# Expert outputs of a mixture-of-experts layer: stored in sorted order and gathered at the end, in place of accumulating stores

**Profile.** One profiled execution on the slowest core, in us unless ns is written; L12 is line 12 of the kernel. 1 busy time (PEld: TensorE's weight loads), 2 busy tenths in 40 slices (PEclk: granted clock), 3 DMA queues, 4 the chain that ended last, 5 costly groups with the idle time before them and its releaser, 6 DMA issues.

```text
span 2883.7 us, 40108 instructions; the slowest of 8 cores (2847.7 to 2883.7 us)
## 1 busy us (share of the span) xinstructions
PE 2284.6 (79%) x12564; PEld 1172.3 (41%) x12564; DVE 1295.7 (45%) x2302; ACT 933.9 (32%) x1799; POOL 690.6 (24%) x725
## 2 busy tenths in 40 slices
PE   2678779989998977869989999946777677687675
PEld 1345434434445644534434443634333333333332
DVE  6576745444446676764543343674222222122221
ACT  3455543422225554563442222311211111121121
POOL 0120001011100102010101200012555555655554
PEclk9998889999998998989999999969988888798897
DMA  5999957568937599984516870627888797788787
GB/s 149 115 116 119 112 71 95 75 92 117 125 39 241 193 119 114 119 120 77 98 28 113 137 92 25 219 74 259 208 211 231 136 211 172 152 225 196 148 205 119
DMA packets 117787, 394.27 MB, mean 137 GB/s; under 512 B 23622, under 2 KB 24646, under 8 KB 112848
## 3 DMA queue, kind: packets, MB, share of 16 engines
q0 software_dynamic: 93408, 328.82, 66.6%
q1 hardware_dynamic: 24176, 62.89, 6.7%
HBM read 659.26 MB, written 175.64 MB: 290 GB/s over the span
## 4 chain that ended last, share of the span: by engine, by line
PE 51%; DMA 16%; issue 11%; DVE 11%; POOL 3%; ACT 3%; another core or an unknown queue 2%; POOLq 1%; DVEq 0%; ACTq 0%; SPq 0%
PE pf L391 37%; DMA out<-yt,rowi 13%; PE pb L391 7%; DMA wall<-wst,widx 3%; POOL out L1478 1%; POOLq L376 1%; PE pf L455 1%; POOL xg L1470 1%; DVE ycv L1113 1%; PE pf L476 1%; DVE rp L1048 1%; PE pf L611 1%; DVE qkb L1035 1%; ACT sqb L754 1%
## 5 line engine op out<-in xcount | busy, mean ns | idle before, releaser
L391 PE MATMUL pf<-wall,xgT 128*128 128x512 bf16 x1520 | 418.5, 425 | 180.7 <-DMA wall<-wst,widx 96.1
L1478 POOL DMA_INDIRECT out<-yt,rowi x190 | 303.9, 1599 | 300.1 <-DMA out<-yt,rowi 237.7
L391 PE MATMUL pf<-hT,wmg 128*128 128x512 bf16 x1536 | 345.6, 382 | 5.5 <-DVEq L376 5.5
L391 PEld LDWEIGHTS pf<-wall,xgT 128*128 128x128 bf16 x1520 | 154.9, 107 | 387.7 <-issue 276.7
L1330 DVE TENSOR_TENSOR actb<-pf,sa 128x512 bf16<-128x512 f32 x95 | 65.7, 691 | 521.4 <-PE pf L391 328.6
L876 ACT ACTIVATE sg<-pf 128x512 f32<-128x512 f32 x192 | 114.5, 597 | 412.9 <-PE pf L391 412.9
L391 PE MATMUL pf<-hT,wcv 128*128 128x512 bf16 x960 | 231.4, 395 | 2.2 <-DVE memT L978 2.2
L391 PE MATMUL pf<-wall,actT 128*128 128x512 bf16 x760 | 188.3, 392 | 52.0 <-ACT actT L927 43.1
L391 PEld LDWEIGHTS pf<-hT,wmg 128*128 128x128 bf16 x1536 | 151.0, 98 | 190.4 <-issue 11.8
L391 PE MATMUL pf<-wqkv,hT 128*128 128x512 bf16 x768 | 186.1, 401 | 25.1 <-POOLq L376 17.9
L921 ACT ACTIVATE sa<-pf 128x512 f32<-128x512 f32 x95 | 56.7, 597 | 349.6 <-PE pf L391 277.5
(11 more groups left out here) (233 smaller groups left out, 3671.4 us busy)
## 6 DMA issues: line engine op xcount, KB each, us to landing
wst<-w_exp POOLq DMA_DIRECT2D x192, 512.0 KB, 29.1
xres<-x SPq DMA_DIRECT2D x32, 512.0 KB, 4.2
out<-x1t SPq DMA_DIRECT2D x64, 256.0 KB, 2.5
wmg<-w_mg POOLq DMA_DIRECT2D x32, 384.0 KB, 7.1
wqkv<-w_qkv POOLq DMA_DIRECT2D x18, 512.0 KB, 10.3
wcv<-w_cv POOLq DMA_DIRECT2D x24, 384.0 KB, 6.0
xt<-x SPq DMA_DIRECT2D x16, 512.0 KB, 5.4
xn<-x SPq DMA_DIRECT2D x16, 512.0 KB, 6.0
```

The costliest lines, as they stand in the source:

```text
L391: ins = e.matmul(out, lhsT=lhs(k), rhs=rhs(k), start=k == 0, stop=k == nk - 1)
L1478: e.indirect_dma_start(out=OUT[h], out_offset=bass.IndirectOffsetOnAxis(ap=rowi[:, b:b + 1], axis=0), in_=yt[b % NY][:, h * 512:(h + 1) * ...
```

**Timings so far.**

- time, median of 3 runs: 2885.25 us (2872.57 to 3118.25)
- the profiled execution: its time: 2885.32 us
- the profiled execution: span of the slowest core: 2883.7 us (cores 2847.7 to 2883.7)
- TensorE matmuls busy: 2284.6 us, 79%
- VectorE, ScalarE, GpSimd busy: 1295.7 us, 933.9 us, 690.6 us
- chain that ended last: accumulating store: 13% of the span
- chain that ended last: weight load from memory: 3% of the span
- GpSimd idle before an accumulating store, for an earlier one: 237.7 us
- TensorE idle for a weight load: 96.1 us
- moved by DMA: 394.27 MB, mean 137 GB/s

**Reference program.**

```python
ids = g_idx * EXPERTS_PER_GROUP + e_idx          # (n, 2)
weights = pg_top * pe_top / jnp.sum(pe_top, axis=-1, keepdims=True)
...
def expert_block(args):
    tok, wt, ex = args
    xb = hf[tok]
    a = xb @ w_gate[ex]
    u = xb @ w_up[ex]
    y = (jax.nn.silu(a) * u) @ w_down[ex]
    return y * wt[:, None].astype(y.dtype)
...
out = jnp.zeros((n, d), h.dtype).at[row_tok].add(ys.reshape(n_rows, d).astype(h.dtype))
...
x = x + merged @ w_out[l]
h2 = _rmsnorm(x, g_ffn[l])
x = x + _hierarchical_moe(h2, ...)
```

**Patch.** Each block's result, not weighted, is stored as a plain 512 KB transfer by the SP queue to a buffer in device memory in which the rows stand in sorted order. The residual goes to a buffer of its own, and no longer to the output. After the last block, GpSimd issues for each of 32 tiles of 128 tokens a load of the residual and two indirect gathers of 128 rows of 4 KB from the sorted buffer, VectorE multiplies each by its weight and adds it to the residual, and ScalarE's queue stores the tile to the output. The table of row weights is dropped, the ring of result tiles grows from 4 to 6, and the output is one tensor in place of two halves.

```diff
-NY = 4
+NSUM = 6
+NY = 6
@@ scalar_program, experts
-                    e.wait_ge(s_add[0], 16 * (b - NY + 1))
-                e.activation(out=yt[b % NY][:, 0:512], in_=PF[2][:], func=AF.Copy, scale=roww[:, b:b + 1]).then_inc(s_yA, 1)
+                    e.wait_ge(s_ysc[b % NY], 16 * (b // NY))
+                e.activation(out=yt[b % NY][:, 0:512], in_=PF[2][:], func=AF.Copy).then_inc(s_yA, 1)
@@ scalar_program, after experts()
+        for i in range(2 * NT):
+            e.wait_ge(s_sum, 2 * (i + 1))
+            e.dma_start(out=OUT[i * 128:(i + 1) * 128, :], in_=sumX[i % NSUM][:]).then_inc(s_out[i % NSUM], 16)
@@ vector_program, block_tables
-                step(e.tensor_tensor(out=rh[:, :, 0, :], in0=along(blkno[:], bb), in1=over(hi64[:, k * 8:(k + 1) * 8], bb), op=ALU.is_equal))
-                step(e.tensor_tensor(out=rh[:, :, 1, :], in0=rh[:, :, 0, :], in1=over(wf[:, k * 8:(k + 1) * 8], bb), op=ALU.mult))
+                step(e.tensor_tensor(out=rh[:], in0=along(blkno[:], bb), in1=over(hi64[:, k * 8:(k + 1) * 8], bb), op=ALU.is_equal))
@@ vector_program
+        def sums():
+            for i in range(2 * NT):
+                q = i % NSUM
+                e.wait_ge(s_sl[q], 48 * (i // NSUM + 1))
+                for c in range(2):
+                    if c == 1:
+                        e.wait_ge(s_sum, 2 * i + 1)
+                    e.scalar_tensor_tensor(out=sumX[q][:], in0=sumY[q][:, c, :], scalar=wgt[:, i, c:c + 1], in1=sumX[q][:],
+                                           op0=ALU.mult, op1=ALU.add).then_inc(s_sum, 1)
@@ pool_program
-        def add_y(b, h):
-            e.wait_ge(s_yA if h == 0 else s_yD, b + 1)
-            if b >= 1:
-                e.wait_ge(s_add[h], 16 * b)
-            e.indirect_dma_start(out=OUT[h], out_offset=bass.IndirectOffsetOnAxis(ap=rowi[:, b:b + 1], axis=0),
-                                 in_=yt[b % NY][:, h * 512:(h + 1) * 512], in_offset=None, compute_op=ALU.add).then_inc(s_add[h], 16)
+        def gather_y(i, last_y):
+            if i >= NSUM:
+                e.wait_ge(s_out[i % NSUM], 16 * (i // NSUM))
+            e.dma_start(out=sumX[i % NSUM][:], in_=X1S[i * 128:(i + 1) * 128, :]).then_inc(s_sl[i % NSUM], 16)
+            for q in range(2):
+                e.indirect_dma_start(out=sumY[i % NSUM][:, q, :], out_offset=None, in_=YS,
+                                     in_offset=bass.IndirectOffsetOnAxis(ap=ypos[:, 2 * i + q:2 * i + q + 1], axis=0),
+                                     bounds_check=last_y, oob_is_err=False).then_inc(s_sl[i % NSUM], 16)
@@ pool_program, experts
-                for h in range(2):
-                    add_y(b, h)
-            for h in range(2):
-                e.wait_ge(s_add[h], 16 * NBLK)
+            for i in range(NY):
+                e.wait_ge(s_ysc[i], 16 * ((NBLK - 1 - i) // NY + 1))
+            for i in range(2 * NT):
+                gather_y(i, last_y)
@@ sync_program
+        def store_y():
+            for b in range(NBLK):
+                at = (b % NSLOT * (NBLK // NSLOT) + b // NSLOT) * 128
+                e.wait_ge(s_yA, b + 1)
+                e.wait_ge(s_yD, b + 1)
+                e.dma_start(out=YS[at:at + 128, :], in_=yt[b % NY][:]).then_inc(s_ysc[b % NY], 16)
```

More of the change, by code:

```diff
@@ L116, in build_nc @@
     W_EXP = din("w_exp", [NEXP, 128, WROW])
-    OUT = [nc.dram_tensor("out%d" % h, [NTOK + 128, 512], F32, kind="ExternalOutput").ap() for h in range(2)]
+    OUT = nc.dram_tensor("out", [NTOK, D], F32, kind="ExternalOutput").ap()
+    X1S = nc.dram_tensor("x1s", [NTOK, D], F32, kind="Internal").ap()
+    YS = nc.dram_tensor("ys", [NBLK * 128, D], F32, kind="Internal").ap()
     H2S = nc.dram_tensor("h2s", [NTOK, D], BF16, kind="Internal").ap()
@@ L279, in build_nc @@
     widx = ar.alloc("widx", [128, NBLK], I32)
-    roww = ar.alloc("roww", [128, NBLK], F32)
     rowi = ar.alloc("rowi", [128, NBLK], I32)
+    ypos = ar.alloc("ypos", [128, 64], I32)
     isnew = ar.alloc("isnew", [128, NBLK], F32)
@@ L293, in build_nc @@
     ohlo = [ar.alloc("ohlo%d" % i, [128, 8, 128], F32) for i in range(2)]
-    rhv = [ar.alloc("rhv%d" % i, [128, 8, 2, NBLK], F32) for i in range(2)]
+    rhv = [ar.alloc("rhv%d" % i, [128, 8, NBLK], F32) for i in range(2)]
     ar = Arena(nc, slot_at + 8 * KB, slot_at + 16 * KB)
@@ L297, in build_nc @@
     tb32 = ar.alloc("tb32", [128, 32, 32], F32)
+    sumY = [nc.alloc_sbuf_tensor_at("sumY%d" % i, [128, 2, D], F32, offset=XT_OFF + 12 * i * KB) for i in range(NSUM)]
+    sumX = [nc.alloc_sbuf_tensor_at("sumX%d" % i, [128, D], F32, offset=XT_OFF + 12 * i * KB + 8 * KB) for i in range(NSUM)]
     sem = nc.alloc_semaphore
@@ L358, in build_nc @@
     s_ymm, s_yA, s_yD = sem("y_mm"), sem("y_by_act"), sem("y_by_dve")
-    s_add = [sem("y_added%d" % h) for h in range(2)]
+    s_ysc = [sem("y_stored%d" % i) for i in range(NY)]
+    s_sl = [sem("sum_rows_loaded%d" % i) for i in range(NSUM)]
+    s_sum, s_out = sem("rows_summed"), [sem("out_stored%d" % i) for i in range(NSUM)]
     NSTAGE = 5
@@ L645, in row_table @@
                 for i in range(8):
-                    ins = e.matmul(PF[3][:, 0:2 * NBLK], lhsT=ohlo[k % 2][:, i, :], rhs=rhv[k % 2][:, i].rearrange("p a b -> p (a b)"),
+                    ins = e.matmul(PF[3][:, 0:NBLK], lhsT=ohlo[k % 2][:, i, :], rhs=rhv[k % 2][:, i, :],
                                    start=k == 0 and i == 0, stop=k == 7 and i == 7)
@@ L1203, in outproj @@
                         if gt >= 2:
-                            e.wait_ge(s_x1s[gt % 2], 32 * (gt // 2))
+                            e.wait_ge(s_x1s[gt % 2], 16 * (gt // 2))
                         hs = slice(h_ * 512, (h_ + 1) * 512)
@@ L1260, in routing @@
             step(e.tensor_copy(out=rki[:], in_=rkf[:]))
+            step(e.tensor_copy(out=ypos[:], in_=rki[:].rearrange("p t q -> p (t q)")))
             step(e.tensor_scalar(out=rkj[:], in0=rki[:], scalar1=127, scalar2=None, op0=ALU.bitwise_and))
@@ L1296, in block_tables @@
             bb = [128, 8, NBLK]
-            wf = wgt[:].rearrange("p t q -> p (t q)")
             for k in range(8):
@@ L1303, in block_tables @@
                                 in1=over(rlo[:, k * 8:(k + 1) * 8], [128, 8, 128]), op=ALU.is_equal).then_inc(s_ohl, 1)
-                step(e.tensor_tensor(out=rh[:, :, 0, :], in0=along(blkno[:], bb), in1=over(hi64[:, k * 8:(k + 1) * 8], bb), op=ALU.is_equal))
-                step(e.tensor_tensor(out=rh[:, :, 1, :], in0=rh[:, :, 0, :], in1=over(wf[:, k * 8:(k + 1) * 8], bb), op=ALU.mult))
-                r4 = rh[:, :, 0, :].rearrange("p (t q) n -> p t q n", q=2)
+                step(e.tensor_tensor(out=rh[:], in0=along(blkno[:], bb), in1=over(hi64[:, k * 8:(k + 1) * 8], bb), op=ALU.is_equal))
+                r4 = rh[:].rearrange("p (t q) n -> p t q n", q=2)
                 e.tensor_tensor(out=r4, in0=r4, in1=tok1[:, k * 4:(k + 1) * 4].unsqueeze(2).unsqueeze(3).to_broadcast([128, 4, 2, NBLK]),
@@ L1310, in block_tables @@
             rt = PF[3]
[L1311 to L1315, removed]
+            step(e.tensor_scalar(out=empty[:], in0=rt[:, 0:NBLK], scalar1=0.0, scalar2=FAR, op0=ALU.is_equal, op1=ALU.mult))
+            step(e.tensor_tensor(out=rowf[:], in0=empty[:], in1=rt[:, 0:NBLK], op=ALU.add))
             e.tensor_scalar(out=rowi[:], in0=rowf[:], scalar1=-1.0, scalar2=None, op0=ALU.add).then_inc(s_rowi, 1)
@@ L1334, in y_copy @@
                 if b >= NY:
-                    e.wait_ge(s_add[1], 16 * (b - NY + 1))
-                e.tensor_scalar(out=yt[b % NY][:, 512:1024], in0=PF[3][:], scalar1=roww[:, b:b + 1], scalar2=None, op0=ALU.mult).then_inc(s_yD, 1)
+                    e.wait_ge(s_ysc[b % NY], 16 * (b // NY))
+                e.tensor_copy(out=yt[b % NY][:, 512:1024], in_=PF[3][:]).then_inc(s_yD, 1)
             xgT_write(0)
@@ L1376, in vector_program @@
         experts()
+        sums()
     def pool_program(e):
@@ L1472, in load_x @@
                                  bounds_check=last_row, oob_is_err=False).then_inc(s_xg[b % NX], 16)
-        def add_y(b, h):
-            e.wait_ge(s_yA if h == 0 else s_yD, b + 1)
-            if b >= 1:
-                e.wait_ge(s_add[h], 16 * b)
-            e.indirect_dma_start(out=OUT[h], out_offset=bass.IndirectOffsetOnAxis(ap=rowi[:, b:b + 1], axis=0),
-                                 in_=yt[b % NY][:, h * 512:(h + 1) * 512], in_offset=None, compute_op=ALU.add).then_inc(s_add[h], 16)
+        def gather_y(i, last_y):
[6 more added lines that the diff above has]
+                                     bounds_check=last_y, oob_is_err=False).then_inc(s_sl[i % NSUM], 16)
         def experts():
             e.wait_ge(s_st, 16 * 6 * NEXP)
-            last_row, last_w = e.to_reg(NTOK - 1), e.to_reg(NEXP * 128 - 1)
+            last_row, last_w, last_y = e.to_reg(NTOK - 1), e.to_reg(NEXP * 128 - 1), e.to_reg(NBLK * 128 - 1)
             e.wait_ge(s_widx, 1)
@@ L1560, in outproj @@
                 e.wait_ge(s_x1, 2 * gt + 2)
-                for h_ in range(2):
```

(14 more changed lines are left out.)

**Outcome.** Faster: a run takes 0.53% less time than it did.

| | before | after |
|---|---|---|
| median | 2875.04 us (2860.54 to 3132.66, 38 runs) | 2858.54 us (2841.03 to 3093.48, 38 runs) |
| ratio after to before | | 0.9947, 95% interval 0.9933 to 0.9961 |
| profiled execution: time | 2885.32 us | 2847.98 us |
| span of the slowest core | 2883.7 us (core 3) | 2846.3 us (core 4) |

The change makes the kernel 0.5% faster, about 15 us. The medians are of all executions; the ratio leaves out those in which a die ran at a lower granted clock.

What follows compares the result with a forecast made beforehand. The prediction took TensorE to bound the loop (656 us, against 503 us of DMA) and bytes the last stage: 1986 - 8 + 686 + 6 + 225 = 2895 us, range 2835 to 2965 us.

Steps and rivals of the forecast that it cites:

- a change within 2%: Whole kernel: a time within 2% of the time before, given chance 0.52, against 0.17 for faster and 0.31 for slower.
- the time of the loop: Expert loop after the change: 656 us of TensorE plus 30 us, 686 us, where the loop before takes 888 us.
- the time of a block: Expert loop: two blocks whose data are there follow each other in 6.91 us; 95 of these are 656 us.
- stalls: Expert loop: 30 us of waiting around bursts of weight loads, added to TensorE's 656 us.
- The last stage: After the loop: 32 tiles of 2.1 MB, 67 MB at 297 GB/s, 226 us (225 us in the sum).
- the last store: Between loop and final gather stage, which cannot start before this store of expert rows: 6 us.
- The way to a slower kernel: Final gather stage: eight cores gathering at once get about 225 GB/s, 298 us, total 2965 us; no chance of its own.
- The smaller tables: Ahead of the expert loop: smaller block tables save about 8 us on VectorE.
- The claim that accumulating stores use the DMA engines badly: Loop before: 119 GB/s at full share; 190 stores with 49.8 MB cost about 418 us of the queue's 777 us.
- start: Beginning of the expert loop: about 1986 us before the change, less 8 us for smaller block tables.

**Why the prediction was wrong.**

The prediction said 2895 us against a median of 2885 us (of three executions; 2875 us over 38), that is 0.3% slower; measured was 0.5% faster, beyond the uncertainty of the runs and on the other side of no change. The measured 2858.5 us lies within the range of 2835 to 2965 us that was given, and a change within 2% was called the most likely case.

The main cause of the outcome: the expert loop became 226 us shorter on the mean of the cores (a block 6.45 us in place of 8.85 us), because the stores no longer accumulate and no longer wait for each other, and what follows the last product lasts 191 us longer than before, because the new last stage moves 67 MB and fills the DMA engines (a share of 0.98 to 1.01) while it does. Both terms were in the prediction; what is left is their small difference, and it came out with the other sign.

Term by term, on the slowest core of each trace:

- **The step that failed: the time of the loop, and in it the time of a block.** The prediction took 6.91 us for a block whose data are there, from two starts on core 3 of the kernel before, called 95 of them (656 us) TensorE's bound, and added 30 us for stalls: 686 us. In the kernel after, the loop of the slowest core lasted 637 us (first gate matmul at 1994 us, last store of expert rows at 2631 us). A block that nothing holds takes 5.85 us (the median on each of the eight cores of the kernel after), 556 us for 95, and 81 us are stalls. The 6.91 us was a disturbed block: TensorE finished the transposes at 2415.5 us, VectorE was free at 2416.0 us, but its copy of them started at 2417.1 us, and the next gate matmul, at 2418.14 us, had waited 0.90 us for it:

```profile
2414.90 0.61 PE L656 MATMUL pb<-ident,xg 128*128 128x128 bf16 x8
```

```profile
2417.09 0.69 DVE L1323 COPY xgT<-pb 128x1024 bf16<-128x1024 bf16 x1 [1.09 <-PE pb L656]
```

  Such late copies stood in 29 of the 95 blocks of core 3 of the kernel before, and in none of any core of the kernel after. The trace of before had the undisturbed block too: on core 4 the products of gate and up start 5.85 us apart (5.85 us is also the median block of cores 4 to 7), as this timeline of its VectorE shows:

```profile
2405.26 0.69 DVE L1330 TENSOR_TENSOR actb<-pf,sa 128x512 bf16<-128x512 f32 x1 [2.99 <-PE pf L391]
...
2411.11 0.69 DVE L1330 TENSOR_TENSOR actb<-pf,sa 128x512 bf16<-128x512 f32 x1 [2.99 <-PE pf L391]
...
2416.96 0.69 DVE L1330 TENSOR_TENSOR actb<-pf,sa 128x512 bf16<-128x512 f32 x1 [2.99 <-PE pf L391]
```

  The chain of the kernel after has both ends of the loop (start, us, what):

```profile
1994.02 6.08 PE pf L399 x15
...
2631.33 3.44 DMA ys<-yt
```

  The two errors, 100 us too much for the blocks and 51 us too little for the stalls, left 49 us too much. That they partly cancelled was luck: with 5.85 us a block and still 30 us of stalls the forecast would have been 2795 us, outside the range and further from the measured time than 2895 us was.
- **The last stage** was given 226 us by bytes at 297 GB/s, and 6 us for the last store. From the start of that store to the end of the span were 215 us; the rate was 319 to 326 GB/s with the DMA share at 0.98 to 1.01. The mechanism was right: with one of the two gathers left out the stretch fell by 56 us, and with 4 buffers in place of 6 it stayed (218.5 us against 222.9 us). The size was 11 us off. The way to a slower kernel that the prediction named, eight cores at only 225 GB/s, did not come: from 2650 to 2750 us all eight had 312 to 323 GB/s. (The loop of the kernel before, from which that rate was said to be taken, moved 196 GB/s from 2010 to 2600 us at a share of 0.84, and the sum with 298 us for the stage gives 2968 us, not 2965 us.) The Trainium skill, "DMA: Bandwidth & Descriptors", section "Specifications", gives about 358 GB/s as the limit of a core's share of HBM. In this stage, where all cores move data at once, the trace stays below it. In the loop, where they do not all do so at the same time, it does not bound a single core: core 5 of the kernel after moved 433 GB/s from 2554 to 2579 us, while core 4 moved 121 GB/s.
- **The smaller tables** were to save 8 us. The first product of the loop came at 1995.9 us in place of 1997.0 us on the mean of the cores: 1 us, for all that the change does ahead of the loop. Slowest core against slowest core, the first gate matmul was 16 us later than the 1978 us forecast, which is how far cores differ at that point.
- **The claim that accumulating stores use the DMA engines badly** was right, as a part: at the end of the kernel before they carried 119 GB/s at full share, and over the whole loop 131 GB/s, where plain stores carried 405 GB/s (the prediction took 347 GB/s). But the prediction explained the old loop, which it put at 888 us (1986 us to the end is 898 us), by DMA time and mentioned the waits without a price. They have one, and the larger: with plain stores that still waited for each other a block took 7.81 us, with the DMA engines idle 0.41 of the time; with accumulating stores that did not wait it took 7.48 us, with the engines at 0.94. Removing the accumulation saved 0.85 to 1.04 us a block, removing the waits 1.18 to 1.37 us, removing both 2.2 us. (The kernels without the waits also had six result tiles in place of four and stored the rows in sorted order; the traces bound what these two can be worth at 0.3 to 0.7 us a block and 0.5 us a block, and the second for accumulating stores alone.)
- **The sum on the slowest core:** start +16, loop -49, last store and stage -16: 2895 - 49 = 2846 us, the span of the profiled execution. The start and the stage cancelled by chance, so with the loop alone put right the prediction would have been 2846 us, 1.4% under the 2885 us that it started from. Against the median of 2858.5 us the miss of the forecast is 36 us.

Why the accumulation costs this much is not settled. The Trainium skill, "Collectives: The Full Stack", section "The bandwidth ceiling: the fold count and why AG ≠ RS ≠ AR", says of the collectives' reduce primitive that it reads two operands for each chunk and is half as fast for it. The packets here agree in size: 178 ns for 2 KB that accumulate, against 84 ns for plain packets of 2 KB in the same trace and 159 ns for plain ones of 4 KB, so 2.1 to 2.2 times as long for a byte. But the counter of bytes read from HBM stands at 659.26 MB both with the accumulating stores and with the same stores made plain. It shows no additional read; as it also stands above the 394 MB that all DMA moved, what it counts is open, and it settles nothing.

**What to carry to other kernels.**

Take the time of an undisturbed step from the median over many steps and several cores, not from a stretch that looks dense: here 18% hung on it, and the sign of the forecast. And take the stalls from a trace too: here 30 us were put down for them and 81 us came. When a chain of transfers is replaced, price the two things it does apart, the DMA time that it fills and the queue that it holds up: here they were worth about two fifths and about a half of the loop's gain, and either can be had without the other. A gather stage put behind the work costs its bytes at the full DMA rate with every compute engine idle; 67 MB gave back 191 of 226 us. Some of these bytes might move beside the matmuls, where the DMA engines had a quarter of 590 us free; that is some 150 us, where 67 MB took about 210 us. The dependences have to allow it, and it was not tried.

**What the runs showed of the hardware.**

- GpSimd needs 1.59 us to issue an accumulating indirect store of 256 KB (median of 190) and 0.99 us for the same store without accumulation.

```profile
L1478 POOL DMA_INDIRECT out<-yt,rowi x190: 1549/1592/1633, 2002.0 to 2872.6; - x190
```

```profile
L1478 POOL DMA_INDIRECT out<-yt,rowi x190: 954/987/1011, 2011.7 to 2787.8; - x190
```

  The first is the kernel before, the second the one with plain stores in its place (duration in ns, minimum, median, maximum).
- The granted clock of the loop is an average over its two levels, 1.2 and 2.4 GHz: 0.87 with TensorE busy 0.72 of the stretch from 2010 to 2600 us in the kernel before, 0.96 with 0.91 in the kernel after. In the last stage, where TensorE runs nothing, it is 0.50, the lower level.
- VectorE's copy of the transposed rows started over 0.5 us later than both its inputs and the engine were ready (0.7 to 2.2 us later in the median of a core) in 6 to 29 of 95 blocks on each of cores 0 to 3 of the kernel before, and in at most 1 on each of cores 4 to 7. With plain stores from GpSimd that wait it was 12 to 22 blocks on each of cores 4 to 7, with accumulating ones that do not wait 16 to 52, with plain ones that do not wait 8 to 57, and none on cores 0 to 3. In the kernel after and in the three others whose stores go by the SP queue there was none on any core. So the late copies go with stores issued by GpSimd, one die at a time, in one profile of each kernel. The cause is open. The Trainium skill, "SBUF — State Buffer", section "Who interferes with whom", tells of a pair of ports that VectorE and GpSimd lock against each other; on core 4 of the kernel before about 80 of the 95 copies became ready while a GpSimd instruction was running, and none of them was late, so that is not shown to be it.
- By which queue plain stores went mattered little: 6.63 us a block from GpSimd, 6.45 us from SP, and 6.33 us against 6.46 us on cores 0 to 3, where neither kernel had late copies. The Trainium skill, "DMA: Bandwidth & Descriptors", section "Issuing engines are not separate DMA queues", says that transfers issued by different engines run on the same 16 DMA engines and that only issuing time is saved; these blocks agree with it.
